# A decoder block on eight cores: weight sums at one step per two chunks, border loads re-ordered, and one DMA turn of P per chunk

## The edit

- The weight sums: 13 steps in the first pass, each spread over two chunks (two sums, then two, then one, then two copies), and 19 in the second pass, up to two per group.
- P is turned by one DMA per chunk, after all four exponentials; before, two DMAs turned a half each, the first after two exponentials.
- Prefix: ring of 8 buffers for the rows in place of 6; the first loads are spaced by waits for the key weights; the key weights of the first pass are copied by GpSimd from the tile that the prefix has loaded, and not loaded again; other weight and constant loads are at other places.
- Borders: the first group of the second pass is fetched one chunk earlier; `wo` is loaded at the start of the second pass; five of the up product's weights are issued from ScalarE's queue; the down product's weights are loaded one step of the up product earlier, in other places of SBUF.

```diff
-NDF = 8
+NSF = 13
...
-        def probs(c, half):
-            sp.wait_ge(ac_ex, 4 * c + 2 * half + 2)
+        def probs(c):
+            sp.wait_ge(ac_ex, 4 * c + 4)
             if c >= 1:
                 sp.wait_ge(pe_pv, 2 * c)
-            sp.dma_start_transpose(out=PTs[:, half], in_=P[:, half].rearrange("p h k -> p (h k)")
-                                   ).then_inc(ld_PT[half], 16)
+            sp.dma_start_transpose(out=PTs[:].rearrange("p s n t -> p (s n) t"),
+                                   in_=P[:].rearrange("p s h k -> p (s h k)")).then_inc(ld_PT, 16)
...
         for c in range(NT):
-            probs(c, 0)
             if c + 1 < NT:
                 keys(c + 1)
-            probs(c, 1)
+            probs(c)
...
-            if c + 1 < 16 + NDF:
-                sp_part_load(sp, c + 1)
-            if c == NT - 2:
+            if c % 2 == 0 and c // 2 + 1 < NSF:
+                sp_part_load(sp, c // 2 + 1, win[(c // 2 + 1) % 2])
+            if c == NT - 3:
...
-            if c < 16 + NDF:
-                sp_part_store(sp, c)
+            if c % 2 == 1 and c // 2 < NSF:
+                sp_part_store(sp, c // 2, wout)
...
         for c in range(NT):
+            s = c // 2
             sink_shift(c)
-            if c < 16 + NDF:
-                sums(c, 0, 3)
+            if s < NSF:
+                sums(s, 0, 2) if c % 2 == 0 else sums(s, 4, 5)
...
             group_root(c)
-            if c < 16 + NDF:
-                sums(c, 3, 5)
+            if s < NSF:
+                sums(s, 2, 4) if c % 2 == 0 else copies(s)
...
         for g in range(NG):
             merge(g, 0)
...
-            if 1 <= g <= 8:
-                down_weights(NDF + g - 1)
+            if 1 <= g <= 9:
+                sums(NSF + 2 * g - 1)
             merge(g, 1)
             merge(g, 2)
             if g >= 1:
                 pool_x1_root(pool, 2 * g - 2)
+            if g <= 9:
+                sums(NSF + 2 * g)
             merge(g, 3)
...
+        load(0)
+        pool.wait_ge(ld_wkf[0], 64)
+        load(1)
+        pool.wait_ge(ld_wkf[1], 64)
+        load(2)
+        load(3)
+        for k in range(8):
+            pool.tensor_copy(out=winA[:, k, KR:KR + 512], in_=wkf[:, k, :]).then_inc(po_kr, 1)
...
-            if p == 7:
-                weights(ld_kr, KR, KR + 512)
...
+        act.wait_ge(st_wp, 16 * 32)
+        act.wait_ge(pe_ys, 4 * NG)
+        load_wu(act, 3)
+        load_wu(act, 4)
         out(NG - 1)
+        for q in range(5, 8):
+            load_wu(act, q)
...
-            if n == NQ - 1:
+            if n == NQ - 2:
                 sp.wait_ge(pe_m, pe_at[NQ - 3, 6])
                 sp_wv(sp, 2)
-        sp.wait_ge(pe_m, pe_at[NQ - 1, 7])
-        sp.wait_ge(pe_m, pe_at[NQ - 2, 6])
-        sp_wv(sp, 3)
+            if n == NQ - 1:
+                sp.wait_ge(pe_m, pe_at[NQ - 2, 6])
+                sp_wv(sp, 3)
```

More of the change, by code:

```diff
@@ L194, in build @@
     xb = sb.ring(6, [128, 2, D], BF16, "xb")
+    xb += [sb.at(bw - 8192, [128, 2, D], BF16, "xb"), sb.at(bw - 4096, [128, 2, D], BF16, "xb")]
     wk = sb([128, 8, 512], BF16, "wk")
@@ L240, in build @@
     assert sb.off == wb
-    vin = sb.at(base + 28672, [128, 2, 2, 1024], F32, "vin")
-    vout = sb.at(base + 45056, [128, 2, 7, 512], BF16, "vout")
-    wu += sb.ring(5, [128, 7, 4, 256], BF16, "wu")
+    vin = [sb.at(base + 28672 + 8192 * i, [128, 4, 512], F32, "vin") for i in range(2)]
+    vout = [sb.at(base + 45056 + 7168 * i, [128, 7, 512], BF16, "vout") for i in range(2)]
     hT.append(sb([128, 8, 512], BF16, "hT"))
     hb.append(sb([128, 5, 4, 256], BF16, "hb"))
+    wx = sb.off
+    wu += sb.ring(5, [128, 7, 4, 256], BF16, "wu")
     late3 = sb.off
@@ L264, in build @@
     wv = {p: sb.at(o, [128, 16, 512], BF16, "wv%d" % p) for p, o in (
-        (4, base + 43008), (5, base + 16384), (1, wb), (2, wb + 16384), (3, wb + 32768), (7, wb + 49152),
-        (6, late3 - 18432))}
+        (4, base + 43008), (5, base + 16384), (1, wx), (2, wx + 16384), (3, wx + 32768), (7, wx + 49152),
+        (6, wb))}
     uc = {p: c2k(o) for p, o in (
-        (5, base + 32768), (1, base + 36864), (2, base + 59392), (7, wb + 65536), (6, late3 + 16384))}
+        (5, base + 32768), (1, base + 36864), (2, base + 59392), (7, wx + 65536), (6, late3 + 16384))}
     yd = [f512(base + 40960), f512(base + 63488)]
-    yf = [f512(wb + 69632), f512(late3 - 2048)]
+    yf = [f512(wx + 69632), f512(wb + 16384)]
     sb.off = late3 + 20480
@@ L276, in build @@
     assert sb.off <= top - 4096
-    ld_ident, ld_gT, ld_wkf, ld_sk = sem("ld_ident"), sem("ld_gT"), sem("ld_wkf"), sem("ld_sk")
-    ld_xp = [sem("ld_xp%d" % i) for i in range(6)]
+    ld_ident, ld_gT, ld_sk = sem("ld_ident"), sem("ld_gT"), sem("ld_sk")
+    ld_wkf = [sem("ld_wkf%d" % i) for i in range(2)]
+    ld_xp = [sem("ld_xp%d" % i) for i in range(8)]
     ld_wv = [sem("ld_wv%d" % i) for i in range(2)]
@@ L288, in build @@
     ld_c1, ld_bias = sem("ld_c1"), sem("ld_bias")
-    ld_kr, ld_ksvs, ld_qr, ld_gr, ld_qs = [sem("ld_w_" + n) for n in ("kr", "ksvs", "qr", "gr", "qs")]
+    ld_ksvs, ld_qr, ld_gr, ld_qs = [sem("ld_w_" + n) for n in ("ksvs", "qr", "gr", "qs")]
+    po_kr = sem("po_kr")
     ld_xin = [sem("ld_xin%d" % i) for i in range(2)]
@@ L293, in build @@
     ld_kd = [sem("ld_kd%d" % i) for i in range(2)]
-    ld_PT = [sem("ld_PT%d" % i) for i in range(2)]
+    ld_PT = sem("ld_PT")
     pe_qr, pe_kr, pe_qs, pe_sv, pe_v, pe_g = [sem("pe_" + n) for n in ("qr", "kr", "qs", "sv", "v", "g")]
@@ L349, in build, with part_at @@
     c_at = {5: 1, 1: 2, 2: 3, 7: 4, 6: 5}
+    UP_SUMS = ((1, 0, 3, ALU.add), (2, 1, 3, ALU.add), (5, 0, 2, ALU.add), (6, 1, 0, ALU.subtract),
+               (7, 2, 3, ALU.subtract))
+    UP_COPIES = ((3, 0), (4, 3))
+    DOWN_SUMS = ((1, 0, 3, ALU.add), (3, 1, 3, ALU.subtract), (4, 2, 0, ALU.subtract), (6, 0, 1, ALU.add),
+                 (7, 2, 3, ALU.add))
+    DOWN_COPIES = ((2, 0), (5, 3))
+    def part_at(s):
+        return 64 * (s // 2 + 1) if s < 16 else 512 + 16 * ((s - 16) // 2 + 1)
     def xT_at(c):
@@ L359, in tr @@
         def tr(i):
-            pe.wait_ge(ld_xp[i // 2 % 6], 16 * (i // 12 + 1))
+            pe.wait_ge(ld_xp[i // 2 % 8], 16 * (i // 16 + 1))
             if i >= 2:
@@ L402, in act_prefix @@
         for i in range(NX):
-            act.wait_ge(ld_xp[i // 2 % 6], 16 * (i // 12 + 1))
+            act.wait_ge(ld_xp[i // 2 % 8], 16 * (i // 16 + 1))
             if i >= 1:
@@ L421, in dve_prefix @@
     def dve_prefix(dve):
-        dve.wait_ge(ld_wkf, 16 * 8)
         dve.wait_ge(ld_gT, 32)
         for k in range(8):
+            if k % 4 == 0:
+                dve.wait_ge(ld_wkf[k // 4], 64)
             dve.tensor_scalar(out=wk[:, k, :], in0=wkf[:, k, :], scalar1=gT[:, k:k + 1], scalar2=None,
@@ L493, in load @@
         def load(p):
[L494 to L501, removed]
+            if p >= 8:
+                pool.wait_ge(pe_pn, 8 * ((p - 8) // 2 + 1))
+                pool.wait_ge(pe_ptr, min(2 * (p - 8) + 2, NX))
+                pool.wait_ge(ac_pss, min(2 * (p - 8) + 2, NX))
+            pool.dma_start(out=xb[p % 8][:], in_=xp_d[p * 256:p * 256 + 256, :].rearrange("(c p) d -> p c d", p=128)
+                           ).then_inc(ld_xp[p % 8], 16)
         def weights(w, c0, c1):
@@ L505, in weights @@
                 pool.dma_start(out=winA[:, k, c0:c1], in_=w_in_d[k * 128:(k + 1) * 128, c0:c1]).then_inc(w, 16)
-        for p in range(16):
-            if p >= 3:
-                pool.wait_ge(pe_ptr, 2 * (p - 3) + 1)
+        load(0)
[6 more added lines that the diff above has]
+            pool.tensor_copy(out=winA[:, k, KR:KR + 512], in_=wkf[:, k, :]).then_inc(po_kr, 1)
+        pool.wait_ge(ld_sk, 16)
+        pool.tensor_scalar(out=nsink[:], in0=nsink[:], scalar1=-1.0, scalar2=None, op0=ALU.mult).then_inc(po_init, 1)
+        for p in range(4, 16):
+            pool.wait_ge(pe_ptr, 2 * (p - 4) + 1)
             load(p)
-            if p == 3:
+            if p == 5:
                 weights(ld_ksvs, KS, KS + 256)
[L513 to L516, removed]
+            if p == 6:
                 weights(ld_qr, QR, QR + 512)
-            if p == 7:
-                weights(ld_kr, KR, KR + 512)
-            if p == 9:
+            if p == 8:
                 for k in range(8):
@@ L525, in pool_prefix @@
                 weights(ld_gr, GR, GR + 512)
-            if p == 13:
+            if p == 14:
                 weights(ld_gr, GR + 512, GR + 1024)
@@ L542, in sp_prefix @@
                 sp.wait_ge(ve_wv, k - 1)
-            if k == 4:
+            if k == 2:
                 for t_, d_ in ((c_dt, c_dt_d), (c_ge, c_ge_d)):
@@ L546, in sp_prefix @@
                 sp.dma_start(out=ktab[:], in_=c_kt_d[0:1, :].partition_broadcast(128)).then_inc(ld_c1, 16)
+            if k == 3:
                 sp.dma_start(out=bias[:], in_=c_bias0_d[:, :].rearrange("p (h k) -> p h k", h=8)).then_inc(ld_c1, 16)
+            if k == 4:
```

(95 more changed lines are left out.)

35 lines of the change are left out of this document (12 added, 23 removed).

## What the kernel has to compute

```
h = RMSNorm_pre(x)
[q_r, k_r, v_r, g_r, q_s, k_s, v_s, gate_r, gate_s] = h @ W_in
y_r = (swish(g_r) * GroupNorm(Retention_chunkwise(q_r, k_r, v_r))) @ W_ret_out
y_s = SWA_GQA_sinks_ALiBi(q_s, k_s, v_s) @ W_swa_out
x  += RMSNorm_post((sigmoid(gate_r) * y_r + sigmoid(gate_s) * y_s) @ W_out)
x  += RMSNorm_post(relu(RMSNorm_pre(x) @ W_up)^2 @ W_down)
```

## The kernel as it stood

| | before |
|---|---|
| median of 3 runs | 2138.62 us |
| profiled execution, its own time | 2139.91 us |
| its span (slowest core) | 2138.2 us |
| spans of the 8 cores | 2113.5 to 2138.2 us |
| PE busy | 1989.6 us (93%) |
| DVE / ACT / POOL busy | 1157.2 / 791.0 / 846.5 us |
| moved by DMA | 369.04 MB, mean 173 GB/s |

### One profiled run, no edit

The page is one execution under the profiler, slowest core; times in us unless marked ns, Lnnn a source line. Parts: engine busy times, 40 slices in busy tenths (PEclk is TensorE's granted clock), DMA queues, the critical chain, the costliest instruction groups (busy, mean ns, idle before and its releaser), DMA issues.

```text
span 2138.2 us, 49640 instructions; the slowest of 8 cores (2113.5 to 2138.2 us)
## 1 busy us (share of the span) xinstructions
PE 1989.6 (93%) x16556; PEld 1382.4 (65%) x16556; DVE 1157.2 (54%) x1963; ACT 791.0 (37%) x1756; POOL 846.5 (40%) x1072
## 2 busy tenths in 40 slices
PE   4889988999999989999999999899999959999997
PEld 2445656666666758767778777788888824444443
DVE  2675555666666643434444435566666635555554
ACT  3453434554445532322323333455555511111111
POOL 2312465665663223535532223455555512111221
PEclk9999999999999999999999999999999989999999
DMA  8976999998997877587666557433333694455541
GB/s 148 176 114 133 221 222 212 229 229 226 227 224 169 149 131 182 172 234 188 170 156 169 139 129 230 150 109 105 105 109 107 214 320 168 167 178 177 179 168 69
DMA packets 372392, 369.04 MB, mean 173 GB/s; under 512 B 247600, under 2 KB 303024, under 8 KB 368176
## 3 DMA queue, kind: packets, MB, share of 16 engines
q1 hardware_dynamic: 355696, 342.27, 58.2%
q0 software_dynamic: 16448, 23.60, 7.7%
HBM read 204.58 MB, written 125.83 MB: 155 GB/s over the span
## 4 chain that ended last, share of the span: by engine, by line
PE 68%; DMA 13%; POOL 7%; SPq 4%; issue 4%; DVE 3%; ACT 0%; DVEq 0%; POOLq 0%; ACTq 0%
PE bank L1503 17%; PE bank L1780 17%; PE bank L1170 15%; PE bank L1224 5%; PE bank L565 5%; POOL wout L1019 5%; DMA wu_s<-wout 3%; PE bank L559 3%; DMA wv_s<-wout 3%; PE bank L385 2%; PE bank L375 2%; DMA uT<-u_s 2%; DMA xb<-xprev 1%; SPq L1419 1%; DMA PTs<-P 1%
## 5 line engine op out<-in xcount | busy, mean ns | idle before, releaser
L1503 PE MATMUL bank<-hb,wu 128*128 128x256 bf16 x2560 | 303.9, 273 | 3.7 <-DVE ud L1630 1.9
L1780 PE MATMUL bank<-wv,uc 128*128 128x512 bf16 x1280 | 284.0, 381 | 18.4 <-ACT junk L1825 15.5
L1503 PEld LDWEIGHTS bank<-hb,wu 128*128 128x128 bf16 x2560 | 250.3, 98 | 37.1 <-issue 7.2
L565 PE MATMUL bank<-winA,xT 128*128 128x512 bf16 (+1 forms) x1288 | 257.1, 356 | 0.0
L1170 PE MATMUL bank<-xTg,wg 128*128 128x256 bf16 x2048 | 236.5, 274 | 1.9 <-DMA xTg<-xs_s 1.9
L1780 PEld LDWEIGHTS bank<-wv,uc 128*128 128x128 bf16 x1280 | 125.6, 98 | 171.7 <-issue 22.7
L1170 PEld LDWEIGHTS bank<-xTg,wg 128*128 128x128 bf16 x2048 | 200.9, 98 | 30.6 <-issue 2.9
L559 PE MATMUL bank<-xT,winA 128*128 128x128 bf16 x3336 | 202.4, 219 | 0.0
L559 PEld LDWEIGHTS bank<-xT,winA 128*128 128x128 bf16 x3336 | 189.1, 98 | 7.4
L565 PEld LDWEIGHTS bank<-winA,xT 128*128 128x128 bf16 x1288 | 116.5, 100 | 115.3 <-issue 14.1
L1689 POOL TENSOR_TENSOR uo<-u 128x512 bf16<-128x512 f32 x128 | 133.6, 1044 | 145.0 <-ACT u L1558 86.3
(11 more groups left out here) (139 smaller groups left out, 3095.4 us busy)
## 6 DMA issues: line engine op xcount, KB each, us to landing
u_s<-uo SPq DMA_DIRECT2D x128, 256.0 KB, 2.3
uT<-u_s SPq DMA_DIRECT2D x16, 2048.0 KB, 8.6
xin<-x SPq DMA_DIRECT2D x32, 512.0 KB, 5.5
win<-w_up SPq DMA_DIRECT2D x64, 256.0 KB, 6.8
xres<-x SPq DMA_DIRECT2D x32, 512.0 KB, 5.2
out<-xres SPq DMA_DIRECT2D x32, 512.0 KB, 3.3
cx<-out SPq DMA_DIRECT2D x16, 1024.0 KB, 5.4
out<-cx SPq DMA_DIRECT2D x32, 512.0 KB, 2.6
```

Of the source, the lines that this page charges most:

```text
L565: ins = pe.matmul(bank[b][:, off:off + n], lhsT=xT[c % 3][:, k, :], rhs=winA[:, k, c0:c0 + n], start=(k == 0), stop=(k == 7))
L1503: ins = pe.matmul(bank[b][:, t * 256:(t + 1) * 256], lhsT=wu[q][:, p - 1, k, t * 128:(t + 1) * 128], rhs=rhs(k), start=(first and t == 0 a ...
L1780: ins = pe.matmul(bank[b][:], lhsT=lhs(k // 2, k % 2), rhs=wv[p][:, k, :], start=(first and k == 0), stop=(k == 15), skip_group_check=not ...
```

## Expected

PE was taken not to bound the first pass while it builds sums (DMA engines at 0.94), but nearly so after the change. Terms -25 + 12 - 9 - 4 + 8 - 6 - 7 = -31 gave 2108 us, range 2080 to 2138.

## Measured

New time over old: 1.0092, so slower.

The changed kernel is slower by 0.9%: its time is 1.0092 times that of before (95% interval 1.007 to 1.0115), with runs of 2155.55 and 2160.87 us. The forecast was 2108 us.

The account below looks back on a forecast made before the run.

Parts of the forecast that it names:

- Thinner weight sums: First pass: one sum step per two chunks brings it near PE's pace, up to 33 us, of which 25 counted.
- A turn of twice the size: First pass: P's single turn lands about 1 us later, 0.4 us of it meeting PE in each of 32 chunks, +12 us.
- The strongest case for "slower": P's turn 2 us late every chunk, +64 us, and second pass waiting for group loads: about 2160 us; slower 0.09.
- just in time: First pass: a half of P lands 3.9 us after issue; products needing it had waited seven times, 16.3 us.
- Moving 11 steps into the second pass: Second pass: 19 sum steps instead of 8, their loads and stores delaying some group loads, +8 us.
- the borders on both its sides: Second pass: group fetched a chunk earlier at its start, -4 us; loads a step earlier at its end, about -6.
- The border to the up product: First of two later borders, PE idle 11.8 us of 47: loads started a step earlier give back about 6 us.
- The prefix: Start: key weights not loaded twice, the first sharing the DMA engines with one load instead of three, -9 us.
- The last border: Second later border, PE idle 21.5 us of 45, DMA at 1.00: loads started a step earlier give back about 7.

## Afterwards

### Why the prediction was wrong

The main cause of the slower time is the single turn of P (the softmax's weights, turned by DMA before PE can use them), issued behind the turn of the keys in SyncE's queue. With P back in two halves and all else changed, the kernel took 2108.2 us, 0.9861 of the time before, where the whole change took 1.0092; the first pass fell from 596.6 to 557.6 us. Most of the turn's cost, 33.6 of 41.5 us in the mean of the cores, falls in the first 16 of 32 chunks, where the thinned sums let GpSimd issue a load of the gate weights next to it. Point by point:

- **Thinner weight sums should give the first pass about 25 us: right in size, but given back.** With P in halves the first pass went from 576.6 to 549.7 us in the mean of the cores, 26.9 us (of which the new prefix and borders may be up to 3.7). With the single turn it gained nothing (591.2 us with 13 steps, 590.6 with 24, the rest of the change in both): the 30 us that PE had waited for the retention output, which stood behind GpSimd's sums, became a longer wait for P.
- **A turn of twice the size should land about 1 us later, and 0.4 us of that should meet PE in each of 32 chunks, +12 us: the step that failed.** The turn cost 41.5 us in the mean of the cores beside the thinner sums (39.0 us on the slowest), and 17.7 us on the kernel before. The prediction priced its size and not the room it had. From the end of the last exponential to the product that needs P, a chunk at PE's full pace has 5.2 us. The keys' turn, which takes 1.2 us to issue, is then being issued, so P starts 0.8 us late; a half that lands in 3.1 us at best has 1.3 us to spare there, a whole that lands in 4.4 at best has none. At its fastest the whole was 1.3 us later than a half, close to the guess; in median it took 6.0 us, where a half took 3.6 in the first pass of the kernel before. With the turn issued ahead of the keys', with the same size, the first pass came down to 558.3 us and the kernel to 2114.1 us. The strongest case for "slower" that the prediction named, 2 us late in every chunk for +64 us, is in part what happened: PE comes to the product 7.1 us after the exponentials in median against 5.2, but the late chunks are mostly the first sixteen, and the cost was 41.5 us.
- **The wait that was read as "just in time" was in half another one.** Of the 16.3 us that PE waited for P before, 9.2 us were one wait at the very end of the first pass; within the pass six waits made 7.0 us.
- **Two costs were added as if independent, and in the first half of the pass they were not.** The turn alone cost 17.7 us, the thinner sums alone gave 26.9, and both together cost 14.6 us (591.2 against 576.6) and did not give 9.2. In chunks 16 to 25 the two do add: there the turn cost 5.1 us without the thinner sums and 5.8 with them. In chunks 0 to 15 it cost 8.7 and 33.6 us. The difference between these stretches in the changed kernel is GpSimd's load of the gate weights, one in each of the first sixteen chunks. With fewer sums ahead of it in GpSimd's program, it is issued in median 1.3 us behind P's turn in even chunks and 1.0 us ahead of it in odd ones, and P lands in 6.6 and 6.1 us; with one sum step per chunk it is issued 2.8 and 3.3 us behind, and P lands in 4.6 and 4.4. The prediction had no term for it.
- **Moving 11 steps into the second pass was to cost 8 us, and the borders on both its sides to give back 10: the second term that failed.** The second pass with its borders grew by 27.4 us (26 in the mean of the cores), and with the sums put back it fell by 30.2. Two parts of it were measured, both on the kernel with P in halves. The first step waits for its load ahead of a merge that PE needs, in GpSimd's program order; with the merge put first, 8.9 us came back. The traffic makes group loads late; with the loads of the steps cut off, 13.4 us came back. Together they are 22.3 us, if they add (no run has both), and 22.0 us is what the kernel with P in halves is longer there than the kernel before (542.4 against 520.3 us, means of the cores).
- **The border to the up product gave 1 us of PE's idle time and not 6**: in the changed kernel the chain of waits runs there through a load of residual rows that took 17.8 us, where the median of such loads is 7.6. That the weight loads, now issued sooner, are what slows it is an argument, not shown.
- **The prefix gave 18.5 us, twice the 9 forecast**, 24.5 in the run with halves. PE's wait for the first key weights fell from 17.7 to 6.9 us and that for the rows from 26.7 to 17.7.
- **The last border**: 2.7 us less idle and 4.1 us in all, of 7 forecast.

The 2108 us forecast is by chance the time with P in halves: there the 12 us for the turn are not paid, the prefix gave more than the prediction had counted, and the second pass lost more.

What stays open is how much of the turn's 33.6 us in the first sixteen chunks the gate-weight load makes; it was not moved alone. That P's landing grows beside it does not come from the order in SyncE's queue alone: in chunks 16 to 25 the turn lands in 4.4 us in median both behind the keys' turn and ahead of it. The Trainium skill says in "DMA: Bandwidth & Descriptors", section "Queues, rings and completion order", that each DMA engine takes the descriptors of a ring in order. No run here shows the rings, and the equal 4.4 us give no sign that the keys' turn ahead of P makes P land later.

### What to carry to other kernels

A transfer that lands just in time is on the critical path: before it is merged with another, measure the slot from its last input to its first use, and subtract the landing time of the full size and what stands ahead of it in its queue. When work ahead of a transfer in an engine's program gets shorter, the transfer starts sooner: look at what it then runs beside, and do not add two effects of one stage before that is known. Work that is moved off a stage needs its transfers and its place in the new stage's queues priced as well: against the 27 us that the sums gave in the first pass stood 22 us in the second, as late loads and one misplaced step.

### What the runs showed of the hardware

- A DMA turn of 128 x 2048 bf16 took at least 4.3 us to land, one of half the size 3.1 us, so two halves one after the other cost more than one whole, but the whole lands later than the second half. The DMA share of the first pass was 0.82 with halves and 0.76 with the turn put first, at the same length (557.6 and 558.3 us). Its issue held SyncE's queue for 1.9 to 2.2 us in median, where a half held it for 1.2.
- The same turn landed in 4.4 us in median in chunks 16 to 25 of the changed kernel and in 6.7 in chunks 0 to 15, where GpSimd issued one load of 128 x 1024 elements beside it, in median 1.0 us ahead of it or 1.3 us behind. The two go together in the traces; no run moved the load alone.
- PE's clock takes part. In the changed first pass PE was busy 541.9 us, and 532.4 us with P in halves, for the same products, at a mean granted clock of 0.98 and 0.99 (means over the pass; the clock itself stands at 1.2 or 2.4 GHz): 9.5 of the 39.0 us are slower matmuls, 29.5 us are idle time. At the border to the second pass, 775.4 to 825.9 us, where PE was busy for only 31.6 of 50.5 us, the mean was 0.88.
- The DMA engines' share was no measure of their cost at either end: the fall from 0.91 to 0.73 in the first pass gave nothing while P was late, and in eight groups of the second pass, where it rose from 0.70 to 0.91, well before the engines were full, late loads cost PE about 13 us (what came back when the loads were cut off, in the kernel with halves).
